# A hybrid streaming encoder layer: both feed-forwards by seven half-size products, and the last two down blocks as one

## The chip, the cores and the metric

The kernel runs on one core of one Trainium2 chip. The metric is device time in microseconds, the median of several runs. A profiled execution gives, beside its own time, the span from its first to its last instruction and a trace of every instruction.

## What is computed

A layer works on 1024 prompt tokens and 8 x 16 sample tokens (1152 in all), D_MODEL = 1024, D_FF = 2816, all in float32. It is feed-forward, mixer (RG-LRU branch, attention branch, merge), feed-forward, each behind an RMS norm and an adaLN shift, scale and gate, and then a final norm.

```python
def swiglu(h, w1, w3, w2):
    return (jax.nn.silu(h @ w1) * (h @ w3)) @ w2

def ffn_sublayer(x, mod, base, g, w1, w3, w2):
    h = modulate(rms_norm(x, g), mod[:, base], mod[:, base + 1])
    gate = 1 + mod[:, base + 2][:, None, :]
    return x + MACARON_W * gate * swiglu(h, w1, w3, w2)
...
        xp = ffn_sublayer(xp, mp, 0, ffn1_norm[l], ffn1_w1[l], ffn1_w3[l], ffn1_w2[l])
...
        xp = ffn_sublayer(xp, mp, 6, ffn2_norm[l], ffn2_w1[l], ffn2_w3[l], ffn2_w2[l])
```

The modulation vectors are `silu(c) @ w_ada + b_ada` (9 x 1024 columns, and 2 x 1024 for the final norm).

## The kernel before

Activations lie with channels on the partitions: eight k-tiles of 128 channels, 1152 tokens in the free dimension, cut into three chunks of 384 (the last chunk has 256 prompt tokens and the 128 sample tokens). A float32 product is made of three fast ones: each operand is split into a rounded `hi` and a rest `lo`, and `mm3` issues `hi*hi`, `hi*lo` and `lo*hi` into one PSUM bank (lines 368, 371, 372). ACT makes `hi` by a copy, POOL or DVE makes `lo` by a subtraction. Weights come as blocks of 128 x 2048 into `w_raw0` or `w_raw1`, and are split into `w_hi` and `w_lo`.

The 2816 hidden columns are worked through as eleven *pairs* of 128-column tiles. "Up" is the two products with w1 and w3 and their gate, "down" the product of that pair's 256 hidden rows with w2, added into `x` by `add_gated` on DVE (one group is a 128 x 384 result, six matmuls, eight d-tiles by three chunks a pair).

The first feed-forward (`ffn_tensor` and its companions on the other engines) does up and down of a pair in turn, both in plain products: six up units of 2 x 24 matmuls, then 24 down groups. The adaLN weights that the rest of the kernel needs are multiplied here too: 36 units of 1 MB, four in each of the first nine pairs (`ada_step`), loaded into `w_raw1`, with a product (line 555) into bank 7 and a turn (line 562) into bank 4. The last pair (`last_body`) puts the next norm's work between its down groups.

The second feed-forward does all eleven up pairs first (`up_tensor`, `up_vector`, `up_scalar`, `up_gpsimd`, `up_sync`) and then all eleven down blocks (`down_tensor` and companions). Its up products use a scheme of seven products and fifteen sums for a 2 x 2 block product: the weight pair is cut into quarters A (512 channels x 128 columns), the activations into quarters B (512 channels x 288 tokens; `s` = 0 or 1 is the half of the tokens), and each of the products M1 to M7 is one bank of 128 x 288, twelve matmuls. The left sums S1 to S4 are made for each weight on DVE (`left_sum`), split by ACT and POOL (`left_hi`, `left_lo`); the right sums T1 to T4 once, at the start (`right_sum`, `right_split_hi`, `right_split_lo`). The products' sums are made on DVE (`c11`, `sum_u`, ..., `c21`) into `gu`, whose halves are stored to DRAM and read back for the down blocks. `x` is spilled to DRAM (`x_kept`) during this, and read back before the down adds. The first pair's first weight runs its seven products for half 0 and then for half 1, since the T sums of half 1 come later; all later blocks alternate halves.

Each engine has its own program, and semaphores with absolute counts keep them in step; SP's order of loads and stores is written out by hand, POOL's and DVE's orders too. The output product before the second feed-forward (`merge_tensor`, last block in the order of chunks, two d-tiles each) is followed by the norm of chunks 0 and 1 inside it (`norm_sum`, line 832; `inverse_all`, line 838; `scale_tile`, line 857), and the norm of chunk 2 at the start of `up_tensor`.

```python
    def mm3(eng, out, whi, wlo, ahi, alo, first, last, opens=None):
        pass1 = eng.matmul(out, whi, ahi, start=first, stop=False)
...
        norm_sum(eng, 2, 2)
        for s in range(2):
            for j in range(7):
                product(0, 0, j, s, first=True)
        block(0, 1)
        with eng.Fori(1, FF_PAIRS) as i:
            block(i, 0)
            block(i, 1)
```

## Time and profile before

| | |
|---|---|
| median of 3 runs | 3348.03 us (3346.68 to 3348.22) |
| profiled execution's own time | 3350.37 us |
| its span, first to last instruction | 3348.5 us |
| granted TensorE clock, mean | 0.984 |
| first feed-forward, first matmul to first projection group's end | 68.8 to 974.2 us |
| second feed-forward, up from the last output product | 2519.3 to 3046.5 us |
| second feed-forward, down and final norm | 3053.1 to 3348.5 us |

The times of the table's lower half are read from TensorE's timeline; they are microseconds from the span's start. A stage in which TensorE is busy throughout is set by the number and length of its matmuls; in the others, one looks for what TensorE waited for.

### The profile page before, as it was taken

How to read it: one execution, taken by the hardware profiler on the slowest of the kernel's cores; microseconds unless marked ns; L12 is line 12 of the kernel's file. 1: busy time of each engine (PE TensorE's matmuls, PEld its weight loads, DVE VectorE, ACT ScalarE, POOL GpSimd, SP SyncE). 2: the span in 40 equal slices, each digit the busy share in tenths (PEclk: the TensorE clock that was granted, in tenths of full speed). 3: DMA queues.
4: the chain of work that ended last, by engine and by line, in shares of the span. 5: the costliest groups of instructions: out<-in, count | busy, mean ns of one | idle time of the engine just before them, and what ended most of it. 6: DMA issues, size and time to landing. Idle time of an engine off the chain costs nothing.

```text
span 3348.5 us, 56363 instructions
## 1 busy us (share of the span) xinstructions
PE 3210.4 (96%) x21187; PEld 3054.2 (91%) x21187; DVE 1442.1 (43%) x2979; ACT 1069.9 (32%) x1781; POOL 1029.5 (31%) x569
## 2 busy tenths in 40 slices
PE   6999999999999999999999998889996999999999
PEld 5899999999989999998878797888996999999999
DVE  6322222222265342551222225776427444445667
ACT  4111111111144233233333415885124333332113
POOL 2222222222241111111110123775136443344344
PEclk8999999999999999999999999999997999999999
DMA  6223322222121321317767754664411212224222
GB/s 224 88 89 97 97 93 88 88 92 71 38 82 38 112 79 66 115 46 244 249 235 256 253 171 121 142 143 140 163 53 63 79 66 78 78 78 178 80 88 76
DMA packets 258323, 388.31 MB, mean 116 GB/s; under 512 B 32790, under 2 KB 186958, under 8 KB 257684
## 3 DMA queue, kind: packets, MB, share of 16 engines
q1 hardware_dynamic: 231476, 352.83, 32.8%
q10 hardware_dynamic: 26720, 33.70, 2.8%
q8 instruction: 91, 1.49, 0.2%
q14 instruction: 36, 0.29, 0.0%
HBM read 316.48 MB, written 65.80 MB: 114 GB/s over the span
## 4 chain that ended last, share of the span: by engine, by line
PE 87%; DVE 4%; issue 3%; ACT 2%; DMA 1%; SPq 1%; POOL 1%; ACTq 0%; DVEq 0%; POOLq 0%
PE psum L368 25%; PE psum L372 25%; PE psum L371 25%; PE psum L2599 2%; PE psum L3080 1%; PE psum L555 1%; PE psum L3099 1%; PE psum L2646 1%; DVE w_lo L3288 1%; PE psum L2613 1%; PE psum L2221 1%; PE psum L562 1%; PE psum L2633 0%; PE psum L3065 0%; PE psum L2232 0%
## 5 line engine op out<-in xcount | busy, mean ns | idle before, releaser
L368 PE MATMUL psum<-acts_hi,w_hi 128*128 128x384 f32 (+1 forms) x3880 | 1317.8, 340 | 30.6 <-issue 20.4
L372 PE MATMUL psum<-acts_hi,w_lo 128*128 128x384 f32 (+1 forms) x3880 | 1282.3, 331 | 0.0
L371 PE MATMUL psum<-acts_lo,w_hi 128*128 128x384 f32 (+1 forms) x3240 | 1079.2, 333 | 0.0
L368 PEld LDWEIGHTS psum<-acts_hi,w_hi 128*128 128x128 f32 x3880 | 734.3, 189 | 68.4 <-issue 53.1
L372 PEld LDWEIGHTS psum<-acts_hi,w_lo 128*128 128x128 f32 x3880 | 733.8, 189 | 0.0
L358 POOL TENSOR_TENSOR w_lo<-w_raw,w_hi 128x2048 fp32r<-128x2048 f32 x73 | 338.4, 4640 | 983.3 <-ACT w_hi L352 983.3
L371 PEld LDWEIGHTS psum<-acts_lo,w_hi 128*128 128x128 f32 x3240 | 611.8, 189 | 3.6
L2084 DVE SCALAR_TENSOR_TENSOR x<-psum,mods,x 128x384 f32<-128x384 f32 (+1 forms) x552 | 314.2, 570 | 191.6 <-PE psum L372 191.5
L2021 DVE TENSOR_TENSOR u_f<-psum,gated 128x384 f32<-128x384 f32 x66 | 36.8, 557 | 529.6 <-ACT gated L1926 529.6
L368 PE MATMUL psum<-u_hi,w_hi 128*128 128x384 f32 x768 | 259.7, 338 | 3.7 <-DVE x L2084 2.3
L372 PE MATMUL psum<-u_hi,w_lo 128*128 128x384 f32 x768 | 258.5, 337 | 0.0
L371 PE MATMUL psum<-u_lo,w_hi 128*128 128x384 f32 x768 | 258.4, 336 | 0.0
L352 ACT ACTIVATE w_hi<-w_raw 128x2048 fp32r<-128x2048 f32 x73 | 138.4, 1909 | 357.4 <-PE psum L368 338.9
L1975 POOL TENSOR_TENSOR u_lo<-u_f,u_hi 128x384 fp32r<-128x384 f32 x66 | 67.3, 1019 | 499.6 <-ACT u_hi L1928 499.6
L371 PE MATMUL psum<-x_lo,w_hi 128*128 128x288 f32 x704 | 210.3, 299 | 0.0
L1926 ACT ACTIVATE gated<-psum 128x384 f32<-128x384 f32 x66 | 32.4, 491 | 484.8 <-PE psum L372 484.8
L1201 POOL TENSOR_TENSOR w_lo<-w_sum,w_hi 128x512 fp32r<-128x512 f32 x88 | 115.6, 1326 | 231.6 <-DVE w_sum L1184 194.1
L2813 DVE COPY kTs<-psum 128x512 f32<-128x512 f32 x64 | 44.3, 692 | 250.9 <-PE psum L2599 250.9
L368 PEld LDWEIGHTS psum<-u_hi,w_hi 128*128 128x128 f32 x768 | 144.8, 189 | 5.2 <-DVE x L2084 2.9
L371 PEld LDWEIGHTS psum<-u_lo,w_hi 128*128 128x128 f32 x768 | 144.8, 189 | 0.1
L372 PEld LDWEIGHTS psum<-u_hi,w_lo 128*128 128x128 f32 x768 | 144.7, 188 | 0.0
L371 PEld LDWEIGHTS psum<-x_lo,w_hi 128*128 128x128 f32 x704 | 135.4, 192 | 0.0
(346 smaller groups left out, 4758.0 us busy)
## 6 DMA issues: line engine op xcount, KB each, us to landing
w_raw<-in_ffn_w SPq DMA_DIRECT2D x66, 1024.0 KB, 5.2
kc<-in_cache_k SPq DMA_DIRECT2D x32, 1024.0 KB, 6.1
vc<-in_cache_v SPq DMA_DIRECT2D x16, 2048.0 KB, 7.7
w_raw<-in_w_ada SPq DMA_DIRECT2D x28, 1024.0 KB, 5.0
w_raw<-in_w_in SPq DMA_DIRECT2D x28, 1024.0 KB, 5.4
u_t<-gu SPq DMA_DIRECT2D x22, 576.0 KB, 2.9
u_raw<-u_t SPq DMA_DIRECT2D x11, 1152.0 KB, 5.2
sp<-sample_bias SPq DMA_DIRECT2D x128, 65.0 KB, 2.5
```

What stands on the lines that cost most here:

```text
L352: eng.activation(w_hi[st][:], w_raw[raw][:], ACT.Copy).then_inc(sem("w_hi_done"), 1)
L358: eng.tensor_tensor(w_lo[st][:], w_raw[raw][:], w_hi[st][:].bitcast(F32), ALU.subtract).then_inc(sem("w_lo_done"), 1)
L368: pass1 = eng.matmul(out, whi, ahi, start=first, stop=False)
L371: eng.matmul(out, whi, alo, start=False, stop=False)
L372: return eng.matmul(out, wlo, ahi, start=False, stop=last)
L555: last = eng.matmul(out[32 * g:32 * g + 32, 0:n], cT[:, k, :], weights[:, k, :], start=(k < 4), stop=(k >= 4), skip_group_check=True)
L1201: eng.tensor_tensor(left(j)[1], full, left(j)[0].bitcast(F32), ALU.subtract).then_inc(sem("up_lo"), 1)
L1975: eng.tensor_tensor(u_lo[:, t, tokens_of(c)], u_f[n % 2][:], u_hi[:, t, tokens_of(c)].bitcast(F32), ALU.subtract).then_inc(sem("u_lo_done" ...
L2021: eng.tensor_tensor(u_f[n % 2][:], ps[2 * (n % 2) + 1][:, 0:CH], gated[n % 2][:], ALU.mult).then_inc(sem("u_free"), 1)
L2084: last = eng.scalar_tensor_tensor(xt[:, d, t0:t0 + cp], bank[:, 0:cp], mods[:, gate, d, 0:1], xt[:, d, t0:t0 + cp], ALU.mult, ALU.add)
L2599: last = eng.transpose(ps[TURNED][:, 128 * m:128 * m + 128], kc[:, 4 * half + m, 128 * p:128 * p + 128], ident[:])
L2813: eng.tensor_copy(kTs[:, x % 4, :], ps[TURNED]).then_inc(sem("sa_kev_v"), 1)
```

## The change

Both feed-forwards now run through the same functions, with `f` = 0 or 1. In each:

- The first pair's up is plain (six units of 2 x 24 matmuls of 384 columns), the other ten pairs are by seven products; then come the down blocks. In the first feed-forward that replaces eleven plain pairs with up and down in turn; in the second it replaces the first of eleven pairs by seven.
- The right operands are no longer made from the normed `x` itself: the plain pair uses `acts_hi` and `acts_lo` as they are; DVE adds these two back together into `x` (`right_whole`, four sums of 128 x 2304), makes the T sums from that, and the quarters B11, B21 and B22 are used where they lie. So the norm before the second feed-forward takes the same way as the others (`scale_tile` into `h_f`, `hi_tiles`, `lo_tiles`), and `shift_tiles` goes.
- `x` is spilled to DRAM in three chunks and read back in three chunks in both. The plain pair's u is stored at once, and its down split reads it from there.
- The adaLN units get a raw buffer of their own (`ada_raw`), bank 7 for product and turn, and places after M2, M6, M3 and M4 of a block: two units a block, four between the second block of pair p and the first block of pair p + 1.
- The order of the products in a block is M1, M2, M5, M6, M7, M3, M4 in place of M1, M5, M2, M6, M3, M7, M4.
- The last two down blocks are one: each of 24 groups accumulates both (twelve matmuls) and is added once. The norm work of the first feed-forward's end, and the final norm's turns and moves, are placed anew between these groups.

```diff
+    def right_whole(eng, f, s, half):
+        rows, part = (LOW, HIGH)[half], slice(2 * HN * s, 2 * HN * s + 2 * HN)
+        if half == 0:
+            for c in range(NC) if s else range(NC - 1):
+                eng.wait_ge(sem(f"x_chunk{c}"), AT(f, f"x_chunk{c}") + 16)
+            eng.wait_ge(sem("h_lo"), NC * (0, 2)[f] + (3 if s else 2))
+        eng.tensor_tensor(x[:, rows, part], acts_hi[:, rows, part].bitcast(F32), acts_lo[:, rows, part].bitcast(F32),
+                          ALU.add).then_inc(sem("right_sum"), 1)
...
+        def block(p, w, row=None):
             for j in range(7):
                 for s in range(2):
-                    product(i, w, j, s)
...
+                    product(p, w, j, s)
+                    if row is not None and (j, s) in ((M2, 1), (M3, 0)):
+                        unit_product(row, 2 * (1 - w) + (j == M3))
+                    if row is not None and (j, s) in ((M6, 1), (M4, 1)):
+                        unit_turn(row, 2 * (1 - w) + (j == M4))
+
+        for n in range(6):
+            plain(n)
         for s in range(2):
             for j in range(7):
                 product(0, 0, j, s, first=True)
-        block(0, 1)
-        with eng.Fori(1, FF_PAIRS) as i:
-            block(i, 0)
-            block(i, 1)
...
+        block(0, 1, 0 if f == 0 else None)
+        with eng.Fori(1, LAST) as p:
+            block(p, 0, p - 1 if f == 0 else None)
+            block(p, 1, p if f == 0 else None)
+        block(LAST, 0, LAST - 1 if f == 0 else None)
+        block(LAST, 1)
```

On DVE, between the plain pair's gates and the first seven products:

```diff
+        plain_gated(2)
+        right_whole(eng, f, 0, 0)
+        right_whole(eng, f, 0, 1)
+        right_sum(eng, f, 0, T3)
+        plain_gated(3)
+        left_sum(eng, f, 0, 0, S1, first=True)
+        left_sum(eng, f, 0, 0, S2, first=True)
+        for j in (T1, T2, T4):
+            right_sum(eng, f, 0, j)
+        right_split_lo(eng, f, 0, T1)
+        plain_gated(4)
+        right_split_lo(eng, f, 0, T2)
+        right_whole(eng, f, 1, 0)
+        right_whole(eng, f, 1, 1)
+        plain_gated(5)
+        left_sum(eng, f, 0, 0, S3, first=True)
+        left_sum(eng, f, 0, 0, S4, first=True)
+        right_split_lo(eng, f, 0, T4)
         c11(0, 0, 0, first=True)
+        right_sum(eng, f, 1, T3)
+        right_sum(eng, f, 1, T1)
...
```

On SP, a pair's loads and stores:

```diff
+        def pair(p, row_before, row):
+
+            load_next(p + 1, 0)
+            if row_before is not None:
+                unit(p - 1, 3, row_before[0], row_before[1] + 768)
+            if row is not None:
+                unit(p, 0, *row)
+            load_next(p + 1, 1)
+            if row is not None:
+                unit(p, 1, row[0], row[1] + 256)
+                unit(p, 2, row[0], row[1] + 512)
+            store_u(p, 0)
+            store_u(p, 1)
...
+        load_down(eng, f, 0, 0, LAST)
+        wait_used(eng, f, LAST, 1, M1)
+        for m in range(2):
+            eng.wait_ge(sem(f"u_stored{m}"), AT(f, f"u_stored{m}") + 16)
+        for t in range(2):
+            eng.dma_start(first_raw(t), runs(u_dram[128 * t:128 * t + 128, :])).then_inc(sem("u_loaded"), 16)
+        load_down(eng, f, 1, 1, LAST)
+        wait_used(eng, f, LAST, 1, M6)
         for c in range(NC):
...
+            eng.wait_ge(sem(f"x_chunk{c}"), AT(f, f"x_chunk{c}") + 16)
+            eng.dma_start(x[:, :, tokens_of(c)], x_kept(c)).then_inc(sem(f"x_chunk{c}"), 16)
+            if c == 0:
+                store_u(LAST, 0)
+                store_u(LAST, 1)
```

The down blocks, and the end of the output product on DVE and ACT:

```diff
+    def down_group(eng, bank, d, tokens, blocks):
+
+        for n, (even, (hi, lo)) in enumerate(blocks):
+            whi, wlo = down_weights(1 if even else 0)
             for t in range(2):
                 last = mm3(eng, ps[bank][:, 0:CH], whi[:, t, 128 * d:128 * d + 128], wlo[:, t, 128 * d:128 * d + 128],
-                           hi[:, t, tokens], lo[:, t, tokens], t == 0, t == 1)
...
+                           hi[:, t, tokens], lo[:, t, tokens], n == 0 and t == 0, n == len(blocks) - 1 and t == 1)
+        last.then_inc(sem("b_full"), 1)
...
+    def last_down(eng, f, s, d, c):
+        eng.wait_ge(sem("y_free"), AT(f, "y_free") + DOWNS - 24 + s * 8 + d - 3 + 1)
+        down_group(eng, last_bank(s, d), d, tokens_of(c), [(False, down_home(1, False)), (True, down_home(2, True))])
...
             if q in (20, 22):
                 inverse_all(eng, 2, (q - 20) // 2)
                 scale_tiles(eng, 2, (q - 20) // 2)
+            if q in (21, 23):
+                lo_tiles(eng, 2, (q - 21) // 2)
+        inverse_all(eng, 2, 2)
+        samples_inverse(eng, 2)
...
-                shift_tiles(eng, c - 1)
+                hi_tiles(eng, 2, c - 1)
```

## Rows read from the trace of the kernel before

**Rows 1.** The profile's page: busy time, share and instructions of each engine.

```profile
PE 3210.4 (96%) x21187; PEld 3054.2 (91%) x21187; DVE 1442.1 (43%) x2979; ACT 1069.9 (32%) x1781; POOL 1029.5 (31%) x569
```

**Rows 2.** Busy time by stage; from:to, length, engines, granted clock, DMA share, GB/s.

```profile
169.50:250.90 81.40, 81.40 (x516) 78.75 (x518) 22.23 (x54) 11.63 (x15) 19.93 (x9) 1.00 0.28 91
900.00:974.20 74.20, 69.60 (x392) 67.71 (x390) 37.45 (x70) 30.82 (x53) 30.86 (x27) 1.00 0.05 19
2519.30:2580.00 60.70, 33.50 (x167) 30.83 (x167) 50.89 (x50) 31.66 (x49) 41.40 (x18) 0.72 0.13 44
2600.00:3000.00 400.00, 400.00 (x3031) 400.00 (x3031) 188.52 (x398) 132.68 (x270) 161.35 (x127) 1.00 0.22 74
3046.50:3053.10 6.60, 0.31 (x4) 0.10 (x2) 1.11 (x3) 0.00 (x0) 6.47 (x2) 0.75 0.91 341
```

**Rows 3.** TensorE's waits, 60 to 200 us, then 2495 to 2580.

```profile
PE psum L555 <- DMA w_raw<-in_w_ada: 6.2, 1, 6.2
...
PE psum L368 <- issue: 17.7, 3, 9.3
PE psum L832 <- POOL z L825: 8.0, 3, 5.0
```

**Rows 4.** ACT's timeline in the second feed-forward's down loop: start, us.

```profile
3082.14 1.90 ACT L1649 ACTIVATE w_hi<-w_raw 128x2048 fp32r<-128x2048 f32 x1
...
3107.10 1.91 ACT L1649 ACTIVATE w_hi<-w_raw 128x2048 fp32r<-128x2048 f32 x1
```

**Rows 5.** The chain that ended last, in order of time: start, us, what.

```profile
72.87 4.37 DVE acts_lo L904 x8
...
169.50 1.00 PE psum L555 x16
...
250.93 1.00 PE psum L555 x16
```

**Rows 6.** The page's DMA issues: KB each, median us to landing.

```profile
w_raw<-in_ffn_w SPq DMA_DIRECT2D x66, 1024.0 KB, 5.2
...
w_raw<-in_w_ada SPq DMA_DIRECT2D x28, 1024.0 KB, 5.0
```

**Rows 7.** Busy time by stage, where the clock fell or DVE is full.

```profile
95.50:100.60 5.10, 5.09 (x26) 3.83 (x27) 1.07 (x3) 0.00 (x0) 0.00 (x0) 0.50 0.38 128
...
3053.10:3058.10 5.00, 5.00 (x20) 5.00 (x21) 1.25 (x3) 0.49 (x1) 0.00 (x0) 0.65 0.84 309
...
3307.60:3318.20 10.60, 9.29 (x53) 8.90 (x52) 10.41 (x23) 7.18 (x16) 7.92 (x7) 1.00 0.01 2
...
3319.40:3322.80 3.40, 3.40 (x15) 3.40 (x14) 0.00 (x0) 1.92 (x5) 2.51 (x3) 0.50 0.00 0
```

**Rows 8.** POOL's and ACT's timelines at the change from up to down.

```profile
3043.18 5.34 POOL L1658 TENSOR_TENSOR acts_hi<-u_raw,acts_hi 128x1152 fp32r<-128x1152 f32 x2 [15.71 <-ACT acts_hi L1647]
3048.44 4.53 POOL L1660 TENSOR_TENSOR w_lo<-w_raw,w_hi 128x2048 fp32r<-128x2048 f32 x1
...
3041.94 2.22 ACT L1647 ACTIVATE acts_hi<-u_raw 128x1152 fp32r<-128x1152 f32 x2 [10.56 <-DMA u_raw<-u_t]
```

**Rows 9.** DVE and POOL by form, 2520 to 2580: busy us, mean ns.

```profile
L1218 DVE TENSOR_TENSOR h_f<-x,sq 128x1152 f32<-128x1152 f32 x1 | 3.8, 3796 | 0.0
...
L1218 DVE TENSOR_TENSOR t_q<-x 128x1152 f32<-128x1152 f32 x1 | 1.4, 1352 | 0.0
...
L1236 POOL TENSOR_TENSOR b_lo_q<-t_q,acts_lo 128x1152 fp32r<-128x1152 f32 x1 | 2.6, 2622 | 1.7 <-ACT acts_lo L1229 1.7
```

**Rows 10.** DVE's timeline in the last down block, adds of chunk 2.

```profile
3311.16 0.28 DVE L2081 TENSOR_TENSOR s_tmp<-psum,mods 128x128 f32<-128x128 f32 x1
...
3312.32 0.28 DVE L2081 TENSOR_TENSOR s_tmp<-psum,mods 128x128 f32<-128x128 f32 x1
```

**Rows 11.** DVE's timeline at the end of the output product.

```profile
2503.80 2.57 DVE L838 RECIPROCAL psum<-psum 128x384 f32<-128x384 f32 x1 [2.46 <-ACT psum L757]
2506.46 4.29 DVE L857 SCALAR_TENSOR_TENSOR x<-x,mods,psum 128x384 f32<-128x384 f32 x8
```

More of the change, by code:

```diff
@@ L656, in setup_vector @@
         eng.sem_inc(sem("x_moved"), CREDIT)
[L657 to L658 removed]
+        eng.sem_inc(sem("y_free"), CREDIT)
         eng.wait_ge(sem("const"), CONSTS)
@@ new lines, in product_in, with slot_free @@
+    def product_in(j, s, first):
+        return ps[j if first else (2 * j + s) % 7][:, 0:HN]
+    def slot_free(eng, f, p, w, j, first):
+        if not first:
+            if w == 1:
+                wait_used(eng, f, p, 0, j)
+            else:
+                wait_used(eng, f, p - 1, 1, j)
+        elif j >= 4:
+            eng.wait_ge(sem("a_full"), AT(f, "a_full") + 6)
+        elif f == 0:
+            eng.wait_ge(sem("ada_full"), FIRST)
+        else:
+            eng.wait_ge(sem("m_full"), 48)
@@ new lines, in wait_raw, with left_sum @@
+    def wait_raw(eng, f, p, w):
+        eng.wait_ge(sem(f"w_raw_loaded{w}"), p * 16 + 16 * ((FFN1_RAWS, FFN2_RAWS)[f][w] + 2))
+    def left_sum(eng, f, p, w, j, first=False):
+        if j == S1:
+            wait_raw(eng, f, p, w)
+        slot_free(eng, f, p, w, j, first)
+        if j in (S2, S4):
+            eng.wait_ge(sem("up_sum"), p * 8 + (AT(f, "up_sum") + 4 * w + {S2: 1, S4: 2}[j]))
+        a11, a12, a21, a22 = (part_of(w, k, m) for k, m in ((0, 0), (1, 0), (0, 1), (1, 1)))
+        one, other, how = {S1: (a21, a22, ALU.add), S2: (left_f(S1), a11, ALU.subtract),
+                           S3: (a11, a21, ALU.subtract), S4: (a12, left_f(S2), ALU.subtract)}[j]
+        eng.tensor_tensor(left_f(j), one, other, how).then_inc(sem("up_sum"), 1)
@@ new lines, in up_gpsimd @@
+    def up_gpsimd(eng, f):
+        if f == 0:
+            for j in range(2):
+                split_lo(eng, B_FFN1 + j, PLAIN_SLOTS[0][j])
+            samples_modulate(eng, 0)
+        for j in (A11, A12, S1, S2):
+            left_lo(eng, f, 0, 0, j)
+        right_split_lo(eng, f, 0, T3)
+        for j in (S3, S4, A22):
+            left_lo(eng, f, 0, 0, j)
+        right_split_lo(eng, f, 1, T3)
+        right_split_lo(eng, f, 1, T4)
+        for j in range(7):
+            left_lo(eng, f, 0, 1, j)
+        with eng.Fori(1, SEVENS) as p:
+            for w in range(2):
+                for j in range(7):
+                    left_lo(eng, f, p, w, j)
@@ new lines, in down1_gpsimd, with down1_vector @@
+    def down1_gpsimd(eng):
+        down_splits_lo(eng, 0)
+        for c in range(NC):
+            for d in range(1, KT):
+                fold(eng, 1, c, d)
+            if c == 1:
+                split_lo(eng, B_PROJ, PROJ_SLOTS[0])
+        samples_modulate(eng, 1)
+    def down1_vector(eng):
+        down_adds(eng, 0)
+        for d in range(KT):
+            last_add(eng, 0, 0, d, 0)
+        for c in (1, 2):
+            for d in range(KT):
+                last_add(eng, 0, c, d, c)
+                if d in (3, 4):
+                    inverse_part(eng, 1, c - 1, d - 3, 2)
+                if d >= 5:
+                    scale_tile(eng, 1, c - 1, 2 * (d - 5))
+                    scale_tile(eng, 1, c - 1, 2 * (d - 5) + 1)
+                if c == 2 and d == 0:
+                    scale_tile(eng, 1, 0, 6)
+                    scale_tile(eng, 1, 0, 7)
+                if c == 2 and d == 1:
+                    lo_tiles(eng, 1, 0)
+        scale_tile(eng, 1, 1, 6)
+        scale_tile(eng, 1, 1, 7)
+        lo_tiles(eng, 1, 1)
```

1615 lines of the change are left out of this document (697 added, 918 removed).

## The prediction

> **What bounds the kernel now.** The page's busy shares come first [rows 1]: TensorE is in matmuls for 96% of the span, and no other engine passes 43%. The busy time by stage [rows 2] then shows where it is not: both feed-forward loops run at 100% with the clock granted in full, and what is lost lies at their edges. The second feed-forward's start (2519.3 to 2580.0) has 33.5 us of matmuls in 60.7 us at a clock of 0.72, its change from up to down (3046.5 to 3053.1) almost none in 6.6. The list of TensorE's waits [rows 3] names one more stall, 6.2 us for an adaLN weight unit in the first feed-forward. So time comes from fewer or shorter matmuls and from better edges; DVE, ACT and POOL matter only where a chain through them ends a wait.
>
> **Price of a matmul.** In the second feed-forward's up loop, 3031 matmuls of 288 columns start in 400.0 us: 132.0 ns each [rows 2]. A down pair has 144 matmuls of 384 columns, and ACT's weight split comes back after 3107.10 - 3082.14 = 24.96 us [rows 4]: 173.3 ns each. A half-size product is 4 k-tiles x 3 passes x 132.0 = 1.58 us.
> - plain up pair: 6 x 2 x 8 x 3 = 288 matmuls, 49.9 us
> - pair by seven products: 2 weights x 2 token halves x 7 x 12 = 336 matmuls, 44.35 us. Column counts fall by 1/8; the time falls by 11%.
>
> The Trainium skill ("TensorE: Matmul & The Clock Gate", "What overlaps and what doesn't") says that a weight load overlaps a running matmul only when the row groups differ, and its section "LDWEIGHTS (loading the stationary operand)" gives 107 ns for a load of 128 columns. Here all row groups are the same; 107 + 288/2.4 would be 227 ns, and a pair of 336 would cost 76.3 us against 76.9 plain, so that seven products save nothing. The trace's 132.0 ns refutes that here.
>
> **First feed-forward** (68.8 to 974.2, that is 905.4 us with the first projection group in it).
> 1. Ten of eleven up pairs change form: 10 x (49.9 - 44.35) = 55.6 us less.
> 2. The 36 adaLN units stay. A pair with four takes 250.93 - 169.50 = 81.43 us [rows 5]; less 3 x 24.96 that is 6.55, or 1.64 a unit (16 matmuls and 4 short ones). They now sit between products, in a bank of their own: 0 us. Cover: the unit's load waits for the product before it. Product 1 of a block comes about 6.3 + 1.3 us into it and product 2 eleven half-size products in, at about 18.7; issue to landing is 5.0 us [rows 6], so it is there at 12.9, 5.8 us early. Weight loads (5.2 us) are issued about 2.5 us into a block for the next but one. DVE's copy of a unit comes after the left sum that waits for M5, at about 10.5, the turn at 13.9. What is queued behind that copy on DVE is the sum for M6, due later. Bounds: 0 and 0.25 us a unit, 9 us.
> 3. The 6.2 us wait goes (units start only after the second seven-pair block has begun), and with it the stretch at half clock behind it, 5.1 us at 0.50 [rows 3, 7], worth 2.5: 8.7 us less.
> 4. New: the change from up to down, which now exists here too. Today POOL's chain u-lo, u-lo, w-lo is 5.34 + 4.53 us behind ACT's first split, which waited for its DMA until 3041.94, and the five microseconds behind it stand at 0.65 of the clock [rows 7, 8]. After: ACT may split once M7 is done, four products (6.3 us) before the end, with the first pair's u loaded long before. Start + 1.2 + 5.34 + 4.6 = 11.2, less 6.3: 4.9, plus 1.8 for the half clock: 6.8 us more.
> 5. New: the start of the sevens. The plain pair gives 50 us in which DVE must form x = hi + lo again (four sums of 2304 elements) and eight T sums, and split five of the eight; POOL splits three and seven weights. A sum of 1152 elements takes 1.35 us alone and 3.8 us when POOL is in one too; POOL's take 2.62 [rows 9]. Alone, the chain just meets the products: S3's slot is free only at the plain pair's end, then ACT's gate, DVE's gated product and sum, ACT's hi and POOL's lo, 0.5 to 1.3 us each in today's up loop, about 4.5 us with hops, against M7's turn at 6.3. With DVE and POOL excluding each other, from the third plain chunk to the T2 split of half two there are 31.4 + 17 = 48.4 us of such work in about 39: a stall of 9.4, with half clock 12.5. Bounds 0 and 12.5; I take 6.5 (both ends about equally near).
> 6. The last two down blocks as one: 24 groups of 12 matmuls (2.08 us) in place of 48 of 6, 24 fewer adds on DVE. Beside POOL's folds an add of chunk 2 takes DVE 1.16 us, from one first instruction to the next's (3311.16 to 3312.32) [rows 10], against 1.04 a group today; with norm work on top the tail runs into waits (900.0 to 974.2: 69.60 us of matmuls in 74.20 [rows 2]; with the slow restarts about 6 us). After, chunk 2 has 8 adds, an inverse, eight scale and eight lo tiles, about 19 us of DVE work in 16.7 us of matmuls, with three banks between: 3 us of waits. 3 us less.
>
> Sum: 55.6 + 8.7 + 3 - 6.8 - 6.5 = 54.0 us less. Three stores of x (4.7 MB) and three loads are added; they are issued behind the weights at about 40 us and before the down adds, and rows show 300 GB/s and more [rows 2], so a chunk takes about 5 us. The second pair's u queues behind the last two: needed 25 us after the first down matmul, there after about 19.
>
> **Second feed-forward** (from 2519.3, the last output product, to the end at 3348.5).
> 1. First pair plain: 49.9 - 44.35 = 5.6 more.
> 2. Today's start: 2519.3 to 3046.5 is 527.2 us for 11 x 44.35 = 487.9, an excess of 39.3, and the waits name it [rows 3]. It goes. The plain pair needs chunk 0 alone. Chunk 0's inverse starts at 2503.80 and its scales at 2506.46 [rows 11]; one add, eight lo tiles (4.4 us [rows 5]) and it is ready at 2515.5, before TensorE is free.
> 3. In its place: the lo tiles delay the add of chunk 2, so ACT's square, the root and the inverse of chunk 1 (queued behind it) slip by 3 us, and the last add to 2525.6; with square and fold 2527.2. TensorE stands from 2523.5 in the middle of the first plain product for norm sum 2: 3.7 + 0.4, plus 2.5 for the clock: 6.6 more. Then the start of the sevens, 6.5 more as above.
> 4. Change to down: 6.6 becomes about 5: 1.6 less.
> 5. Tail: in 3307.6 to 3318.2 DVE is busy 10.41 of 10.60 us and TensorE 9.29, then the clock is at 0.50 for 3.4 us [rows 7]. With 2.08 us a group this goes: 3 less. The final 10 us after the last group stay.
>
> Sum: 39.3 + 1.6 + 3 - 5.6 - 6.6 - 6.5 = 25.2 us less. Together 79.2: 3348.5 becomes 3269.3. The profiled execution took 3350.37, 1.9 us more than its span, and the median is 3348.03, so the same difference from the median gives **3269 us**. All between the feed-forwards is untouched.
>
> **Rivals.**
> - *A, DVE and POOL shut each other out fully*: both starts stall 12.5 instead of 6.5, 3281 us. For: 3.8 us rows beside 1.35. Against: adds that read PSUM do not show it. The Trainium skill ("SBUF — State Buffer", "SBUF: two separate sides") has exactly this: the shared port pair is an exclusive lock, against DVE work with two SBUF inputs. By it the time is A's. Chance 0.20, inside the forecast's range.
> - *B, the starts are as bad as today's*: an excess of 39.3 in each, so 32.8 + 26.2 us lost again: 3328 us. For: the same T sums on the same engines. Against: TensorE has 50 us of plain work meanwhile. Chance 0.07.
> - *C, no stall at the starts*: 3269 - 2 x 6.5 = 3256 us. For: the chain alone just meets the products. Against: the 3.8 us rows. Chance 0.15, inside the range.
> - *D, slower than before*: the units wait for their loads, because one buffer serves all and SP issues them in line with weight loads and u stores. Each of the 20 blocks would have to lose more than 79.2 / 20 = 4.0 us, so a unit would need 5.8 + 4.0 + 5.0 = 14.8 us from issue to landing. At 6 us a block it would be 3269 + 20 x 6 = 3389 us. For: the single buffer, and today's 6.2 us wait for a unit [rows 3]. Against: 5.0 us at the median [rows 6], and TensorE at 81.40 of 81.40 us in a pair with four units through one buffer today [rows 2]. Chance 0.03.
>
> **From cases to numbers.** Forecast with A and C as its edges 0.85 (3252 to 3294: starts +-12, units up to 9, switches and tails +-5), B 0.07, D 0.03, left over (larger gain, or an unforeseen stall short of B) 0.05. The range 3252 to 3294 leaves out about 2 in 10. A difference of under 0.2% (6.7 us) can't be told from none; B is still faster by 0.6%. Faster 0.96, same 0.01, slower 0.03.
>
> **What will show it.** Up loop of feed-forward one: 4 units in 44.35 + 6.55 = 50.9 us a pair, TensorE at 100%. At its change to down a gap near 5 us. In feed-forward two: a first plain matmul near 2519 on its old time axis, a wait of about 4 for norm sum 2, waits totalling 3 to 12 in the first seven-pair, DVE sums at 3.8 where POOL splits. Wrong if the pair period in the loop exceeds 50.9 (units not hidden), if the down start waits for x or the second u, or if the sevens start more than 15 us late.

## The result, and the profile after

| | before | after |
|---|---|---|
| median | 3348.1 us (4 runs) | 3322.7 us (3320.3 to 3327.6, 4 runs) |
| ratio to before, 95% interval | | 0.9926 [0.9908, 0.9943] |
| profiled execution, span | 3350.4, 3348.5 us | 3321.7, 3319.9 us |

The change is faster, by 25 us where 79 were forecast: 3322.7 lies outside the range of 3252 to 3294. The gain is clear of the scatter, but small, 0.7%. The span splits at three matmuls that both kernels have: the first of feed-forward one, the first of the forget gate's product (`wfl`, with which the mixer begins) and the first norm sum inside the output product.

| stage, us | before | after | change | forecast |
|---|---|---|---|---|
| up to feed-forward one | 68.8 | 70.1 | +1.3 | 0 |
| feed-forward one | 906.6 | 885.1 | -21.5 | -54.0 |
| between | 1526.5 | 1523.7 | -2.8 | 0 |
| output product's end, feed-forward two, final norm | 846.7 | 841.0 | -5.7 | -25.2 |

The page of the changed kernel: busy time, share and instructions of each engine, against [rows 1].

```profile
PE 3165.6 (95%) x21619; PEld 3007.1 (91%) x21619; DVE 1622.5 (49%) x3287; ACT 1140.8 (34%) x1936; POOL 1107.0 (33%) x631
```

TensorE's busy time fell by 44.8 us, the span by 28.6: some 16 us went into new idle time, and part of the busy time itself is matmuls at half clock (a granted clock of 0.50, the lower of TensorE's two levels, 1.2 GHz in place of 2.4). Busy time by stage of the changed kernel (columns as in [rows 2]): a pair with four adaLN units; the start of the sevens; the change from up to down; the start of the merged last two blocks; the tail of feed-forward one; feed-forward two's up loop, its change and its merged blocks.

```profile
224.57:276.61 52.04, 51.18 (x416) 48.19 (x417) 22.23 (x53) 15.10 (x30) 17.81 (x14) 1.00 0.43 144
132.80:139.60 6.80, 5.87 (x24) 5.87 (x25) 6.13 (x6) 2.45 (x3) 6.80 (x4) 0.50 0.01 2
643.00:652.00 9.00, 4.19 (x16) 4.03 (x15) 1.62 (x4) 0.00 (x0) 4.90 (x2) 0.81 0.83 284
874.60:890.60 16.00, 4.82 (x17) 4.53 (x16) 1.36 (x6) 4.02 (x3) 9.65 (x3) 0.68 0.22 69
900.00:955.00 55.00, 46.49 (x251) 45.01 (x250) 39.81 (x71) 21.82 (x40) 27.45 (x19) 0.97 0.13 54
2600.00:3000.00 400.00, 400.00 (x3019) 400.00 (x3018) 180.27 (x393) 133.56 (x266) 156.95 (x123) 1.00 0.23 78
3006.00:3011.40 5.40, 0.58 (x5) 0.38 (x3) 0.92 (x2) 0.00 (x0) 5.17 (x2) 0.90 0.67 217
3238.50:3256.10 17.60, 6.42 (x22) 6.13 (x21) 2.04 (x8) 6.39 (x7) 9.65 (x3) 0.61 0.00 1
```

The fourth and the last row are in no term of the sum: 16.0 us with 4.8 of matmuls, and 17.6 with 6.4, at the same place of both feed-forwards. TensorE's waits (total, times, longest) from 60 to 640, behind the setup's, then 640 to 990, then 2470 to 3320, against [rows 3]:

```profile
PE psum L541 <- DVE mods L628: 7.8, 9, 0.9
PE psum L354 <- POOL w_lo L1030: 4.2, 1, 4.2
...
PE psum L354 <- POOL w_lo L1610: 11.2, 1, 11.2
PE psum L817 <- POOL sq L810: 5.0, 2, 4.6
PE psum L354 <- issue: 4.8, 1, 4.8
PE psum L354 <- DVE x L2000: 3.8, 2, 3.6
...
PE psum L354 <- POOL w_lo L1610: 11.2, 1, 11.2
PE psum L817 <- POOL z L810: 7.8, 2, 6.8
PE psum L354 <- issue: 4.8, 1, 4.8
PE psum L354 <- POOL w_lo L1030: 4.2, 1, 4.2
```

The list reads almost as a list of what was mis-sized. The 4.8 "issue" is the change from up to down and the 4.2 the start of the sevens, both forecast. The 11.2, the nine waits for `mods`, and those for `sq`, `z` and `x` were not. Line 1610 is POOL's weight split of a down block. (A block's u and weight are split into hi and lo parts; the buffers that hold these parts are called its homes below.) ACT's timeline and then POOL's at that place (start, us, engine, line, what, idle time before):

```profile
875.09 2.22 ACT L1598 ACTIVATE u_hi<-sq 128x1152 fp32r<-128x1152 f32 x2 [20.83 <-PE psum L358]
877.22 1.90 ACT L1600 ACTIVATE w_hi<-w_raw 128x2048 fp32r<-128x2048 f32 x1
...
876.34 5.20 POOL L1608 TENSOR_TENSOR u_lo<-sq,u_hi 128x1152 fp32r<-128x1152 f32 x2 [14.94 <-ACT u_hi L1598]
881.49 4.50 POOL L1610 TENSOR_TENSOR w_lo<-w_raw,w_hi 128x2048 fp32r<-128x2048 f32 x1
```

ACT had stood for 20.8 us waiting for TensorE: block 10 takes the homes of block 8 (`u_hi`, `u_lo`, weight slot 1), so its split may begin only when block 8 is done. In the kernel before, block 9's 25 us [rows 4] lay over this split. The merge makes every group of block 9 a group of block 10 too, so nothing is left to lie over it. The chain is 1.25 + 5.20 + 4.50 us and hops: a gap of 11.52 us in each feed-forward, and then half clock until 890.6 and 3256.0, worth 2.2 and 3.0 us more.

Two more unforecast gaps stand in the tail of feed-forward one. DVE's timeline of the changed kernel, then POOL's:

```profile
927.57 9.43 DVE L881 SCALAR_TENSOR_TENSOR acts_lo<-h_f,mods,acts_hi 128x384 fp32r<-128x384 f32 x8
949.49 4.33 DVE L881 SCALAR_TENSOR_TENSOR acts_lo<-h_f,mods,acts_hi 128x384 fp32r<-128x384 f32 x8
...
928.89 4.85 POOL L344 TENSOR_TENSOR w_lo<-w_raw,w_hi 128x2048 fp32r<-128x2048 f32 x1 [1.82 <-ACT w_hi L338]
949.56 5.11 POOL L810 TENSOR_TENSOR sq<-sq 128x384 f32<-128x384 f32 x1 [0.42 <-ACT sq L802]
```

The same eight lo tiles take DVE 9.43 us where POOL's weight split runs beside them, and 4.33 where POOL's fold does; but that fold, 1.0 us elsewhere, takes 5.11, from the tiles' start to 0.85 us after their end. Each side loses in turn. The adds behind the first come late (gap 3.9 at 937.9), and the norm sum behind the second (gap 4.9 at 954.7).

### The profile page after: what moved, and what is told of

The parts are those of the page before. It is cut to its first block and busy times, and to the rows that moved or that the text cites. A ratio compares the mean times of both kernels' runs of the same rounds, so it can differ in the third digit from the quotient of the medians.

```text
span 3319.9 us, 58632 instructions
## 1 busy us (share of the span) xinstructions
PE 3165.6 (95%) x21619; PEld 3007.1 (91%) x21619; DVE 1622.5 (49%) x3287; ACT 1140.8 (34%) x1936; POOL 1107.0 (33%) x631
## 5 line engine op out<-in xcount | busy, mean ns | idle before, releaser
L354 PE MATMUL psum<-acts_hi,w_hi 128*128 128x384 f32 (+1 forms) x3552 | 1191.5, 335 | 35.4 <-POOL w_lo L1610 22.4
L358 PE MATMUL psum<-acts_hi,w_lo 128*128 128x384 f32 (+1 forms) x3552 | 1156.7, 326 | 0.0
L344 POOL TENSOR_TENSOR w_lo<-w_raw,w_hi 128x2048 fp32r<-128x2048 f32 x44 | 205.0, 4658 | 836.2 <-ACT w_hi L338 836.2
L1030 POOL TENSOR_TENSOR w_lo<-w_sum,w_hi 128x512 fp32r<-128x512 f32 x160 | 212.3, 1347 | 474.3 <-DVE w_sum L1013 449.6
L1030 POOL TENSOR_TENSOR w_lo<-w_raw,w_hi 128x512 fp32r<-128x512 f32 x120 | 158.1, 1321 | 137.3 <-ACT w_hi L1020 137.1
L1023 ACT ACTIVATE w_hi<-w_sum 128x512 fp32r<-128x512 f32 x160 | 101.3, 634 | 283.8 <-DVE w_sum L1013 282.8
L354 PE MATMUL psum<-x_r,w_hi 128*128 128x288 f32 x640 | 191.1, 299 | 0.2
L357 PE MATMUL psum<-x_r,w_hi 128*128 128x288 f32 x640 | 189.4, 296 | 0.0
L358 PE MATMUL psum<-x_r,w_lo 128*128 128x288 f32 x640 | 188.8, 295 | 0.0
L354 PE MATMUL psum<-u_hi,w_hi 128*128 128x384 f32 x480 | 162.2, 338 | 0.0
L354 PEld LDWEIGHTS psum<-x_r,w_hi 128*128 128x128 f32 x640 | 120.3, 188 | 8.1 <-issue 4.1
```

Source lines behind the costliest of these rows:

```text
L344: eng.tensor_tensor(w_lo[st][:], w_raw[raw][:], w_hi[st][:].bitcast(F32), ALU.subtract).then_inc(sem("w_lo_done"), 1)
L357: eng.matmul(out, whi, alo, start=False, stop=False)
L358: return eng.matmul(out, wlo, ahi, start=False, stop=last)
L1023: eng.activation(left(j)[0], left_f(j), ACT.Copy).then_inc(sem("up_hi"), 1)
L1030: eng.tensor_tensor(left(j)[1], full, left(j)[0].bitcast(F32), ALU.subtract).then_inc(sem("up_lo"), 1)
```

## The experiments

Twelve kernels, in three groups; each group shared its runs of the kernel before. Columns: the three stages of the table above from the profiled execution, the median, and the ratio to before. The kernels of the three groups (1 to 4, 5 to 8, 9 to 12) are compared across groups by their stages or ratios.

| kernel | FFN 1 | between | FFN 2 | median | ratio, 95% interval |
|---|---|---|---|---|---|
| changed | 885.1 | 1523.7 | 841.0 | 3322.7 | 0.9926 [0.9908, 0.9943] |
| 1 third home | 876.2 | 1536.3 | 832.3 | 3314.6 | 0.9889 [0.9872, 0.9905] |
| 2 merge undone | 887.1 | 1525.1 | 832.2 | 3315.8 | 0.9898 [0.9881, 0.9914] |
| 3 bias early | 878.1 | 1526.9 | 841.5 | 3314.3 | 0.9889 [0.9872, 0.9905] |
| 4 fold first | 880.3 | 1523.0 | 841.9 | 3318.7 | 0.9909 [0.9892, 0.9925] |
| 5 T3 on DVE | 883.9 | 1520.3 | 839.5 | 3319.1 | 0.9914 [0.9900, 0.9927] |
| 6 projection split early | 881.8 | 1524.0 | 841.1 | 3318.3 | 0.9919 [0.9905, 0.9932] |
| 7 third home, weight first | 872.8 | 1534.9 | 829.2 | 3309.4 | 0.9881 [0.9866, 0.9896] |
| 8 all repairs | 854.1 | 1534.3 | 817.0 | 3275.9 | 0.9779 [0.9766, 0.9793] |
| 9 longer code alone | 885.1 | 1532.7 | 842.0 | 3335.4 | 0.9957 [0.9942, 0.9973] |
| 10 all, longer code still | 853.5 | 1520.1 | 818.6 | 3265.7 | 0.9747 [0.9732, 0.9762] |
| 11 all, 144 waits ahead | 852.3 | 1520.6 | 817.0 | 3264.9 | 0.9749 [0.9734, 0.9764] |
| 12 all, merge undone | 867.2 | 1520.7 | 819.5 | 3285.8 | 0.9811 [0.9797, 0.9824] |

The medians of kernels 4, 5 and 6 differ from the changed kernel's by about what the runs scatter, so the stages decide there. The stages are of one execution each; the stage between, in the kernels that do not touch it and have no pause in it, still scatters from 1520.1 to 1525.1.

**1. A third home for block 8.**

```diff
         if i is FIRST_P:
             return u_q[:], u_u[:]
+        if even == 2:
+            return acts_hi[:, 4:6, :], acts_lo[:, 4:6, :]
...
-            eng.wait_ge(sem("b_full"), i * 24 + (AT(f, "b_full") - 24))
+            eng.wait_ge(sem("b_full"), i * 24 + (AT(f, "b_full") - (72 if i is LAST_P else 24)))
...
             body(n * 2 + 2, True)
+        body(7, False)
+        body(8, 2)
         down_ready(eng, f, FF_PAIRS - 2)
```

> Edit: block 8 of the down blocks gets homes of its own (its u in acts 4 to 5, its weight in the third slot), so that the split of block 10 waits for block 6 and no longer for block 8. Theory: the gap of 11.52 us ahead of the merged last two blocks (886.24 and 3250.08 in the changed kernel) is the split of block 10, which is held until block 8 is done, because both take the same home, and the merge needs both splits before its first matmul. Then both gaps go, with the stretch at half clock behind each (about 2.8 and 3.5 us): 14.3 + 15 = 29 us less than the changed kernel, 3294 us, ratio to the kernel before 0.984. Rival: what is late is u's load of block 10 (it is issued only after the split of block 9, which itself waits for block 7); then a gap of 2 to 6 us stays in each and the time is 3300 to 3312.

The gaps of 11.52 us became 2.35 and 2.23; feed-forward one lost 8.9 us and feed-forward two 8.7. So the homes were the cause of the larger part. POOL's timeline of this kernel at the merged blocks' start, then SP's and DVE's:

```profile
850.63 5.33 POOL L1611 TENSOR_TENSOR acts_lo<-sq,acts_hi 128x1152 fp32r<-128x1152 f32 x2 [15.08 <-ACT acts_hi L1601]
855.93 4.62 POOL L1613 TENSOR_TENSOR w_lo<-w_raw,w_hi 128x2048 fp32r<-128x2048 f32 x1
862.52 5.31 POOL L1611 TENSOR_TENSOR u_lo<-sq,u_hi 128x1152 fp32r<-128x1152 f32 x2 [1.98 <-ACT u_hi L1601]
867.77 4.58 POOL L1613 TENSOR_TENSOR w_lo<-w_raw,w_hi 128x2048 fp32r<-128x2048 f32 x1
...
855.99 0.38 SPq L1567 DMA_DIRECT2D sq<-u_t  x1
...
868.01 4.49 DVE L2009 TENSOR_TENSOR x<-x,s_tmp 128x128 f32<-128x128 f32 x1
```

Block 10's u has one raw buffer with block 9's; it is loaded from 855.99, and POOL idles 1.98 us for it: the rival's late load has a part in the rest, and kernel 7, which uses that idle time, shows how much. Two things end together before TensorE starts at 872.56: POOL's weight split at 872.35, and at 872.50 a DVE add of the sample tokens (`x` and `s_tmp`, both in SBUF), 0.28 us elsewhere, which ran beside that split. The profile puts the wait down to the add. The stage between, which the edit doesn't touch, came out 12.6 us longer; kernels 7 and 9 take that up. The median fell by 8 us, not 29.

**2. The merge undone.** Block 9 is a block of its own again, the last 24 groups have six matmuls.

```diff
-        down_ready(eng, f, FF_PAIRS - 2)
+        body(FF_PAIRS - 2, False)
         down_ready(eng, f, FF_PAIRS - 1)
...
-        down_group(eng, last_bank(s, d), d, tokens_of(c), [(False, down_home(1, False)), (True, down_home(2, True))])
+        down_group(eng, last_bank(s, d), d, tokens_of(c), [(True, down_home(2, True))])
```

> Edit: the merge alone is undone; block 9 is a block of its own again, and the last 24 groups have six matmuls of block 10. Theory (the merge is what made block 10's split stand in the open): the 11.5 us gaps go, since block 9's 25 us now lie over the split of block 10; in exchange the tails have groups of 1.04 us against adds of 1.16 us and 24 more adds. By the prediction's term the tails lose 3 us each more than with the merge, so 3322.7 - 29 + 6 = 3300 us or a little more, as three banks are left for them: up to 3310. Rival (the merge is a gain as forecast and the gap comes from elsewhere, for instance from x or weight loads): the gaps stay and the time rises above 3325.

The gaps of 11.5 us are gone in both, so the merge made them. The rival is out; the median, 3315.8, is above the 3300 to 3310 expected. Feed-forward two gained 8.8 us, feed-forward one lost 2.0. TensorE's waits there, 640 to 990:

```profile
PE psum L817 <- POOL sq L810: 11.0, 3, 6.7
PE psum L354 <- DVE x L2000: 5.2, 2, 3.8
PE psum L354 <- issue: 4.8, 1, 4.8
PE psum L354 <- DVE x L1995: 1.9, 1, 1.9
```

With groups of 1.04 us the tail runs into DVE and POOL for some 17 us of these (one of the `x` waits, 1.4 us, lies at 670, in the down loop).

**3. The bias ahead of the W sums.**

```diff
             ahead(S2)
+            if row is not None:
+                unit_bias(row, n)
             for s in range(2):
                 sum_w(p, w, s)
             for s in range(2):
                 c22(p, w, s)
-            if row is not None:
-                unit_bias(row, n)
```

> Edit: in feed-forward one's up blocks DVE adds a unit's bias ahead of the two W sums instead of behind both second-quarter outputs. Theory: the second unit product of a block waits 1.15 us for that bias, once a pair, since it sits behind the outputs that wait for M7; the period of a pair of blocks falls from 52.04 to 50.9 us, and the kernel by 9 to 10 us, 3313 us, ratio 0.9895. Rival: the 1.15 us are the product's own cost in place (restart, the bank, a load), then the period stays at 52.0 and the time at 3322. A third outcome: the bias now waits for the turn in front of the W sums and delays M7's bank; then the period grows.

The `mods` waits left the list. One pair's period of this kernel, from unit product to unit product:

```profile
221.56:272.67 51.11, 51.11 (x418) 48.12 (x417) 22.33 (x53) 15.06 (x30) 17.80 (x14) 1.00 0.44 146
```

52.04 became 51.11, against 44.35 + 6.55 = 50.9 in the forecast, and the stage lost 7.1 us, a little less than the 9 to 10 expected. The theory holds. The stage between, which this edit doesn't touch, has a pause of its own in this kernel; it is taken up behind kernel 11.

**4. DVE waits for POOL's last fold before the lo tiles.**

```diff
+        eng.wait_ge(sem("sq_folded"), fold_count(1, 2, KT - 1))
         lo_tiles(eng, 1, 1)
...
             if q in (21, 23):
+                eng.wait_ge(sem("sq_folded"), fold_count(2, (q - 19) // 2, KT - 1))
                 lo_tiles(eng, 2, (q - 21) // 2)
```

> Edit: DVE waits for POOL's last fold of a chunk's squares before it starts eight lo tiles, in feed-forward one's tail (chunk 2) and in the output product (chunks 0 and 1). Theory: DVE's run of lo tiles, each of which reads two SBUF operands, shuts POOL out until it ends; the fold that took 5.11 us (949.56) and the one of 4.45 us (2490.32) take 1.0 us, the norm sums behind them start earlier, and the gaps fall from 4.89 to about 1 us and from 7.09 to about 3.6 us: with the clock 7 to 9 us less, 3315 us. Rival: the folds are long for another reason (a wait for ACT's square, slow POOL): then they stay long, the lo tiles only slip, and the time is 3322 to 3328.

POOL's timeline of this kernel, the fold that took 5.11 us:

```profile
950.10 1.00 POOL L810 TENSOR_TENSOR sq<-sq 128x384 f32<-128x384 f32 x1 [0.41 <-ACT sq L802]
```

Nothing but its company changed, so it was long because of the lo tiles; feed-forward one lost 4.9 us. In the output product the gap at the second norm sum fell from 7.09 to 3.63, but the one at the third rose from 1.34 to 4.98: 8.4 and 8.6 in sum, no gain. In kernels 1, 3 and 7, which do not touch that place, it is 3.9 and 4.0 to 4.1; the changed kernel's 7.09 was an unlucky meeting of fold and tiles, while the sum of about 8 stays. That part of the theory was wrong. What costs there should then be the order of adds, scale tiles and squares; kernel 8 changes it.

**5. T3's lo split on DVE.** The first line stood in POOL's order between S2 and S3; the other three are DVE's.

```diff
-        right_split_lo(eng, f, 0, T3)
...
+        right_split_lo(eng, f, 0, T3)
         right_split_lo(eng, f, 0, T4)
         c11(0, 0, 0, first=True)
```

> Edit: the lo split of T3 for the first token half moves from POOL to DVE (ahead of T4's). Theory: the stall of 4.5 us at the start of the sevens (133.73 and 2564.75) is POOL's row of S2 lo (2.27 us, held until DVE's S4 sum at 125.2), T3 lo (3.74 beside DVE's sums) and S3 lo (2.39), after which M7 may go; without T3 in that row S3 is there 3.7 us earlier, the gap falls to about 1 us and the half clock goes: 5 to 6 us less in each feed-forward, 3311 us against 3322.7. Rival A of the prediction (DVE and POOL shut each other out wherever both read two SBUF operands): the work only changes sides, later T sums and splits of half two come as much later, and a wait of 3 us or more appears at a product of half two; 3318 to 3323 us.

The wait of 4.2 us in one piece became smaller ones, 110 to 160:

```profile
PE psum L354 <- POOL w_lo L1030: 2.9, 4, 1.3
```

Where one gap of 4.49 was there are five, of 1.64, 0.80, 0.80, 0.79 and 1.02 from start to start, and with the last one's 0.7 the waits are 3.6 us for 4.2. The half clock behind them went, but the stretch of the seven-product blocks is only 2.6 and 2.2 us shorter (517.6 for 520.2, 450.3 for 452.5), and the stages 1.2 and 1.5. Not the 5 to 6 expected: POOL now takes 8.23 us for three left splits from 127.45 where they took 7.0. So the row of POOL's was the cause of the one long wait, but most of the wait only changed its form. Of rival A little came: a second small wait, not one of 3 us.

**6. The first projection weight's split ahead of chunk 1's squares.**

```diff
+        eng.wait_ge(sem("b_full"), 216)
+        split_hi(eng, B_PROJ, PROJ_SLOTS[0], PROJ_RAWS[0])
         for d in range(KT):
             square(eng, 1, 1, d)
...
-            if c == 1:
+            if c == 0:
                 split_lo(eng, B_PROJ, PROJ_SLOTS[0])
```

> Edit: the split of the first projection weight, on ACT and POOL, moves ahead of chunk 1's squares and folds in feed-forward one's last down blocks. Theory: the gap of 3.9 us at 937.85 is DVE's eight lo tiles of chunk 0, which took 9.4 us for 4.3 because POOL's 4.85 us of weight lo ran beside them (one of them alone took 4.99 us); the adds behind them came late. Then the lo tiles take 4.3 us, that gap falls under 1 us, and the stage is 4 to 5 us shorter, 3318 us. Rival: eight lo tiles are too long for three banks in any case (4.3 us and three more instructions against 6.2 us of banks, less what the adds were behind already): the gap only falls to 2 or 3 us.

DVE's timeline of this kernel, the eight tiles that took 9.43 us:

```profile
927.53 5.08 DVE L881 SCALAR_TENSOR_TENSOR acts_lo<-h_f,mods,acts_hi 128x384 fp32r<-128x384 f32 x8
```

The gap of 3.9 us at 937.9 is gone, and the theory holds. But the gap at the second norm sum behind it grew from 4.9 to 6.0 us, and the stage is only 3.3 us shorter, not 4 to 5.

**7. The third home, and block 10's weight split ahead of its u split.**

> Edit: the third home of the earlier experiment, and block 10's weight split ahead of its u split. Theory: what was left of the gap before the merged blocks (2.35 and 2.23 us) is the chain block 9's split, u load of block 10 (5.3 us), u split, weight split; POOL stood idle for 2 us in it, before u's split. With the weight first the gap is 0 to 0.5 us: 2 to 5 us less than with the third home alone, 3310 us. It also shows whether the projection loop, which came out 11 us longer in that run with two waits of TensorE for nothing that the profile shows, does so again; if it goes with the length of TensorE's program, it does, if it was chance, the time is about 3300.

The gap before the merged blocks is gone in both feed-forwards: no start to start there is above 0.7 us. Against the changed kernel the stages are 12.3 and 11.8 us shorter, 24.1 together, where the gaps and their half clock were put at 28; in feed-forward one the gap at the second norm sum grew from 4.9 to 6.5 us meanwhile. The stage between is long again, 1534.9.

**8. All repairs**, and the output product's end put in another order (chunk 2's inverse goes behind the first gate of the plain pair, and ACT's last square ahead of its hi tiles):

```diff
-            if q in (20, 22):
-                inverse_all(eng, 2, (q - 20) // 2)
-                scale_tiles(eng, 2, (q - 20) // 2)
-            if q in (21, 23):
-                lo_tiles(eng, 2, (q - 21) // 2)
-        inverse_all(eng, 2, 2)
-        samples_inverse(eng, 2)
+            if q in (20, 23):
+                inverse_all(eng, 2, q // 23)
+            if q in (21, 23):
+                scale_tiles(eng, 2, q // 23)
+                lo_tiles(eng, 2, q // 23)
```

> All repairs together: third home and weight first, bias early, DVE's wait for the last fold in feed-forward one's tail, first projection weight split early, T3 lo on DVE, and in the output product's end the scale and lo tiles of a chunk placed behind the add that the next norm sum needs, with ACT's last square ahead of its hi tiles. Sum of the parts, from the profiled stages: 29 + 10 + 5 + 4.5 + 11 + 8 = 67 us less than 3322.7, that is 3256 us; 3267 if the projection loop takes 11 us more as in the run with the third home. If the prediction's steps were right but for the waits named so far, this lands within 10 us of its 3269.

3275.9 us, against 3267 with the long stage between, which it has: the parts were put at 67 us, and the two feed-forward stages are 55.0 shorter. At the output product's end the waits for the second and third norm sum, 8 us together in the others, are gone. Feed-forward one takes 854.1 us (forecast: 906.6 - 54.0 = 852.6), the last stage 817.0 (forecast: 821.5). TensorE's waits of this kernel from 60 to 970, behind the setup's:

```profile
PE psum L354 <- issue: 5.5, 2, 4.8
PE psum L354 <- POOL w_lo L1030: 2.9, 4, 1.3
PE psum L817 <- POOL sq L810: 1.9, 2, 1.5
PE psum L354 <- DVE x L2015: 0.7, 1, 0.7
```

**9. The longer code alone.** Blocks 7 and 8 are written out behind the loop, with the old homes and waits.

```diff
-    LOOPED = (FF_PAIRS - 3) // 2
+    LOOPED = (FF_PAIRS - 5) // 2
...
             body(n * 2 + 2, True)
+        body(7, False)
+        body(8, True)
```

> Edit: the changed kernel with its last two looped down blocks (7 and 8) written out behind the loop, with the same homes and waits; nothing else. TensorE executes the same matmuls, but its program is 288 matmuls longer in each feed-forward, ahead of the projections. Theory: the 11 us that the projection loop took more in every kernel with the third home (two restarts of 1.5 and 3.0 us in each of two iterations, and the clock behind them) comes from the length or place of TensorE's code. Then this kernel's stage from the first projection group to the output product's end is 1534 us in place of 1524, with the same restarts, and the time is 3331 to 3334. Rival: it has to do with what the third home touches (acts tiles, weight slot 2); then the stage stays 1524 and the time 3322.

3335.4 us, 12.7 more than the changed kernel (10 by the ratios), for the same matmuls; 9.0 of it are in the stage between. The third home was innocent. TensorE's waits in the mixer's projections (975 to 1440) of this kernel, of which the changed kernel has neither:

```profile
PE psum L354 <- issue: 5.1, 2, 2.7
PE psum L2150 <- ACT st L2220: 2.5, 2, 1.3
```

They come in pairs, 1.64 and 2.73 us at 1243 to 1247, and 1.57 and 3.01 at 1385 to 1389, a loop's period of 142 us apart: where the projection loop turns to its second and its third iteration. Behind each pair the clock is at half for 3.4 us.

**10 and 11. All repairs, with TensorE's code in two other places**: with blocks 5 and 6 written out too, and with 144 waits long met ahead of the first plain product.

```diff
+        if f == 0:
+            for _ in range(144):
+                eng.wait_ge(sem("ada_full"), 1)
         for n in range(6):
             plain(n)
```

> Edit: the kernel with all repairs, with blocks 5 and 6 written out as well (another 288 matmuls of code in each feed-forward). If the cost goes with the mere amount of TensorE's code, the middle stage is 1534 or longer, 3276 or more; if it goes with where the loop's code falls, it can come out at either 1524 (3265) or 1534. The down blocks themselves should not change: the third home's gaps stay at zero.

> Edit: the kernel with all repairs and 144 waits that are long met, ahead of TensorE's first plain product (3 to 7 us in which TensorE waits for the first normed chunk anyway). By the theory that the place of the loop's code decides, the restarts in the projection loop (1.4 and 3.0 us, twice) move or go: stage 1524 to 1534, time 3265 to 3276. If both they and their places stay as they were, it is not the place.

Both lose the pauses: 1520.1 and 1520.6 between, 3265.7 and 3264.9 us. More code than in kernel 8 costs nothing, so it is not its amount, and its place matters. The page's row of the DMA queue whose instruction packets keep pace with TensorE's code (packets, MB, share), of the changed kernel, then 9, 10 and 11:

```profile
q8 instruction: 99, 1.62, 0.2%
```

```profile
q8 instruction: 121, 1.98, 0.2%
```

```profile
q8 instruction: 108, 1.77, 0.2%
```

```profile
q8 instruction: 103, 1.69, 0.2%
```

Kernel 11 has the extra code once and 4 packets more, kernel 10 twice and 9 more; kernel 9 has it once and 22 more, and kernel 8, with the same code, 121 packets too. So about 18 packets of 16.4 KB are code brought a second time. The times of these packets in the traces show it directly. In the changed kernel one comes at 1218.1 us and the next at 1517.9, so both back branches are taken with no packet of this queue. In kernel 9 there are 18 between 1214.2 and 1519.3, nine for each iteration from the second on. Kernels 10 and 11 have none from 1193.6 to 1489.8 and 1490.4.

The Trainium skill has the mechanism ("Runtime: NRT & Kernel Launch", "Instruction fetch mechanics"): code is fetched ahead in a straight line in 16 KiB blocks, and a taken branch whose target lies outside a window of two blocks waits for a fetch. The trace agrees on the packet size and on the place, a loop's back branch. It does not agree on the window: packets come 22 to 24 us apart in such code, so an iteration of 142 us is six to seven blocks by an estimate from these times, and in the changed kernel and in kernels 10 and 11 the branch back over them costs nothing.

The place of the code isn't the whole condition either. Kernel 3 runs TensorE's program of the changed kernel unaltered (its edit is in DVE's order), and it has one such pause, at the second back branch (1368.6 to 1371.8), with nine packets between 1367 and 1489 and 107 in all. From its list for 975 to 1440, and its row of the queue:

```profile
PE psum L2144 <- issue: 2.9, 1, 2.9
```

```profile
q8 instruction: 107, 1.75, 0.2%
```

What else decides, for instance how far the fetching had run ahead when the branch came, is not shown.

**12. All repairs, the merge undone, no third home.**

> Edit: all repairs but the third home; instead the merge is undone, so that TensorE's code is as long as in the changed kernel. What the merge is worth when nothing else waits: by the prediction's term 3 us in each feed-forward's tail, so 3 to 6 us more than the merged kernel in the two feed-forwards (854 and 817 us there), but with the projection loop undisturbed (1524 in place of 1534) the whole is 3269 to 3273 us, a little under 3276. Rival: three banks and groups of 1.04 us against adds of 1.16 us cost more, as in the kernel where only the merge was undone (gaps of 1.75 to 7.0 us, 18 us in all, in feed-forward one's tail, part of which the repairs take away): then 3280 or more.

Feed-forward one takes 867.2 us against 854.1 merged, feed-forward two 819.5 against 817.0, and the median is 20 us above kernels 10 and 11. The rival was right: with groups of 1.04 us and three banks feed-forward one is 13 us longer. (The profiled execution, 3278.2 us, is the fastest of this kernel's; the others took 3284.8 to 3289.0, and what they lost is not in a trace.)

## Why the prediction was wrong

The step that failed is item 6 of feed-forward one and item 5 of feed-forward two, the last two down blocks as one, 3 us less each. It priced the groups and the adds, and never asked what was queued behind the splits: whose homes block 10 takes, and what lay over its split until now. Measured: 11.5 us of gap and 2.2 to 3.0 of half clock each, 28 us together; kernels 1 and 7 (it goes with a home of its own) and 2 (it goes with the merge undone) show it. Of the 28, kernel 7 got 24.1 back; in feed-forward one the difference went into a longer wait for the second norm sum, in feed-forward two it is not traced. The merge itself is worth more than forecast once this is mended: 13.1 and 2.5 us against the same kernel without it (8 against 12).

Point by point:
- **Prices**: right. The up loop holds 3019 matmuls in 400 us, 132.5 ns each, and kernel 11 does feed-forward one in 852.3 us against 852.6. That this is so close is in part luck: kernel 11's start of the sevens costs 3.6 us and not the 6.5 of the forecast.
- **Item 2, adaLN units at 0**: 1.15 us a pair, 10.4 us in all, just above the bound of 9. Their loads were never waited for, so rival D had no part. The bias of a unit stood on DVE behind outputs that wait for M7; I had looked at what is queued behind the unit's copy and not at what is ahead of its bias. Kernel 3.
- **Item 4, up to down**: 4.9 and 1.8 us forecast; gaps of 5.10 and 5.11, the clock behind them at half to 651.7 and 3017.1, worth 1.7 and 2.9. Right.
- **Item 5, start of the sevens**: 6.5 forecast; 4.49 and 4.47 of gap, and behind them 5.9 and 5.2 us of matmuls at half clock, worth 2.9 and 2.6: 7.4 and 7.1. Right in place and about in size, though 6.5 was only a middle between two bounds; neither A (12.5), B (39) nor C (0). Kernel 5 shows which row of POOL's it is.
- **Item 6, tail of feed-forward one**: 3 us of waits forecast, two of 3.6 and 4.6 found, each from DVE and POOL in each other's way (kernels 4 and 6: 4.9 and 3.3 us). Rival A's mechanism was real; I had looked for it at the starts alone. The Trainium skill ("SBUF — State Buffer", "SBUF: two separate sides") has it as an exclusive lock that the first comer holds for a whole instruction; 5.11 us beside the tiles and 1.00 without them agree, and the fold's loss runs through a row of eight tiles, longer than one instruction of DVE's.
- **Feed-forward two, items 1 to 3**: from the last output product (2501.2) to the up's end (3006.2) 505.0 us against 527.2 before, 22.2 less; forecast 39.3 - 5.6 - 6.6 - 6.5 = 20.6. Right as a sum, in part by luck: the third norm sum's wait, 6.6 with its half clock in the forecast, was 1.0 with none. But the stretch before it, from the first norm sum on, grew from 17.4 to 22.3 us: the second norm sum's wait (7.1 us) came where none was put. Item 4: 1.5 less, forecast 1.6.
- **Down blocks and final norm**: 295.4 became 308.6, forecast 3 less: item 5 again.

Together: 28 us of the merged start, 10 of the units, 8 in feed-forward one's tail and 5 ahead of feed-forward two make 51 us; the span's gain was 28.6 where 79.2 were forecast, 50.6 short.

## What to carry to other kernels

When two steps are merged, list for each of their inputs which buffer it takes, who frees it and what ran meanwhile: a split that was covered by the first step stands open when both must be ready at once. For a wait that is priced at nothing, look at what is ahead of the releasing instruction on its engine, not only at what is behind it. And an experiment that changes the length of unrolled code needs a control of the same length, since a loop far behind it may cost 10 us more or less; a shift of timing on another engine did the same once, for 3 us (kernel 3).

## What the runs showed of the hardware

- The place of TensorE's code, with the same matmuls, moved the whole kernel by 10 to 13 us (3335.4 against 3322.7; 3275.9 against 3265.7 and 3264.9). 144 idle waits ahead of a stretch in which TensorE waits anyway cost less than they saved.
- A loop of TensorE's with an iteration of 142 us turned without one packet of instructions in the changed kernel, and brought nine an iteration in kernels 1, 7, 8 and 9, with pauses of 4.4 to 4.6 us in two pieces (from start to start) at each back branch. Kernel 3, with the changed kernel's TensorE program, brought nine after one branch of two, with a pause of 3.2 us.
- DVE and POOL block each other both ways: a fold of 1.0 us took 5.1, eight lo tiles of 4.3 us took 9.4, and one of those eight alone, begun at 929.16, 4.99. Which side loses depends on who comes first. An add with both operands in SBUF, 0.28 us alone, took 4.49 beside POOL's weight split (kernel 1, 868.01), while the sixteen adds with one operand in PSUM from 850.45 to 866.35 took 0.62 each, whether a split of POOL's ran beside them or not.
- A stall of 11.5 us cost 2.2 to 3.0 us more in half clock once the matmuls were back; gaps of 3.9 and 4.9 us in feed-forward one's tail were each followed by 3.4 us of it (from 938.4 and 955.5), nine gaps of 1.15 us by none.
